# Taking two sets of filling products out of TensorE's waits in a two-block transformer kernel

### Which function is being tuned?

```
proj = h @ w_in[l]
(aq, ak, av, iq, ik, iw, bq, bf, bi, bg, cq, ckv, ckpe, gate_logits) = jnp.split(proj, split_pts, axis=-1)
o_a = dsa_attention(...)   # attention over 64 chosen keys
o_b = hgrn2_mixer(bq, bf, bi, bg, lower_bounds[l], hgrn_out_norm[l])   # the recurrence; bi are its values
q_c = (rms_norm(cq, mla_q_norm[l]) @ mla_w_qb[l])    # latent attention: queries from 384 latent columns
kv_c = (rms_norm(ckv, mla_kv_norm[l]) @ mla_w_kvb[l])
```

### What does the change do?

Two calls of `keep_warm` are deleted, with the wait for a bank that each begins with. The calls at the start of the kernel stay.

```diff
@@ -733,8 +733,6 @@
                 elif name in ("w_bi", "w_sv"):
                     n0 = BLOCKS[name[2:]]
                     if i == 0:
-                        if name == "w_bi":
-                            keep_warm(n0, 5)
                         bank_free(n0 + 1)
                     for half in range(2):
                         half_ready(g, half)
@@ -772,7 +770,6 @@
                         m.then_inc(S("part_done"), 1)
                 elif name == "w_qb":
                     if i == 0:
-                        keep_warm(BLOCKS["q_c"], 9)
                         pe.wait_ge(S("mla_split"), 1)
                     for b in range(3):
                         n = BLOCKS["q_c"] + 3 * i + b
```

### What does the profiler show before the change?

One profiled execution on the slowest core, in us unless ns is written; L12 is line 12 of the kernel. 1 busy time (PEld: TensorE's weight loads), 2 busy tenths in 40 slices (PEclk: granted clock), 3 DMA queues, 4 the chain that ended last, 5 costly groups with the idle time before them and its releaser, 6 DMA issues.

```text
span 1103.7 us, 22357 instructions
## 1 busy us (share of the span) xinstructions
PE 1074.3 (97%) x8832; PEld 1041.2 (94%) x8832; DVE 756.8 (69%) x1114; ACT 605.3 (55%) x899; POOL 65.1 (6%) x77
## 2 busy tenths in 40 slices
PE   8999999999999999999999999999789999999998
PEld 7899899899999999999999999988678999999998
DVE  6888897647776665667666667666776876666666
ACT  5447745476565454556555445455775565454553
POOL 0000000000320000110000001040000300000010
PEclk9999999999999999999999999999898999999999
DMA  6345434325555554655555456454324445554553
GB/s 247 118 160 173 153 120 153 115 99 176 185 183 199 190 190 155 204 207 178 209 190 192 156 187 224 158 191 153 115 77 141 170 186 195 195 195 164 197 206 114
DMA packets 32285, 188.19 MB, mean 171 GB/s; under 512 B 4056, under 2 KB 7520, under 8 KB 14432
## 3 DMA queue, kind: packets, MB, share of 16 engines
q1 hardware_dynamic: 31808, 186.27, 48.0%
q0 software_dynamic: 416, 1.06, 0.4%
HBM read 185.47 MB, written 1.06 MB: 169 GB/s over the span
## 4 chain that ended last, share of the span: by engine, by line
PE 87%; DVE 7%; ACT 4%; issue 2%; DVEq 0%
PE acc L603 80%; PE area_t L603 4%; PE area_a L603 3%; DVE wlo L1438 2%; ACT L1087 1%; ACT s_a L1087 1%; ACT he L1087 1%; ACT whi L1087 1%; DVE s_after L1991 0%; PE area_t L870 0%; ACT f_p L1087 0%; DVE pp L1474 0%; DVE tmp L1616 0%; ACT s_z L1087 0%; ACT n2r L1087 0%
## 5 line engine op out<-in xcount | busy, mean ns | idle before, releaser
L603 PE MATMUL acc<-hs,whi 128*128 128x256 f32 x3600 | 629.1, 279 | 5.5 <-DVE wlo L1438 4.0
L603 PEld LDWEIGHTS acc<-hs,whi 128*128 128x128 f32 x3600 | 547.1, 188 | 11.2 <-issue 8.1
L603 PE MATMUL acc<-hs,wlo 128*128 128x256 f32 x1800 | 500.3, 278 | 0.0
L1087 ACT ACTIVATE whi<-raw 128x1024 fp32r<-128x1024 f32 (+2 forms) x378 | 357.5, 981 | 164.4 <-PE acc L603 146.5
L1438 DVE TENSOR_TENSOR wlo<-raw,whi 128x1024 fp32r<-128x1024 f32 (+3 forms) x258 | 274.5, 1105 | 94.8 <-ACT whi L1087 94.0
L603 PEld LDWEIGHTS acc<-hs,wlo 128*128 128x128 f32 x1800 | 338.9, 188 | 0.2
L603 PE MATMUL acc<-hid,whi 128*128 128x256 f32 x1056 | 181.0, 277 | 0.2 <-DVE wlo L1438 0.2
L603 PEld LDWEIGHTS acc<-hid,whi 128*128 128x128 f32 x1056 | 159.4, 188 | 0.4 <-DVE wlo L1438 0.4
L603 PE MATMUL acc<-hid,wlo 128*128 128x256 f32 x528 | 146.1, 277 | 0.0
L1525 DVE TENSOR_TENSOR wlo<-raw,whi 128x1024 fp32r<-128x1024 f32 x120 | 141.1, 1218 | 4.5 <-ACT whi L1087 4.5
L1538 DVE TENSOR_TENSOR hbuf<-acc,sbuf 128x256 f32<-128x256 f32 x66 | 28.0, 424 | 115.9 <-PE acc L603 112.0
(11 more groups left out here) (316 smaller groups left out, 1077.2 us busy)
## 6 DMA issues: line engine op xcount, KB each, us to landing
raw<-in_w_gu SPq DMA_DIRECT2D x66, 1024.0 KB, 4.8
raw<-in_w_dn SPq DMA_DIRECT2D x48, 704.0 KB, 4.0
raw<-in_w_up SPq DMA_DIRECT2D x10, 1024.0 KB, 4.8
raw<-in_w_gates1b SPq DMA_DIRECT2D x8, 1024.0 KB, 4.6
raw<-in_w_out SPq DMA_DIRECT2D x8, 1024.0 KB, 4.7
raw<-in_w_qk SPq DMA_DIRECT2D x8, 1024.0 KB, 4.9
raw<-in_w_gates SPq DMA_DIRECT2D x8, 1024.0 KB, 4.8
raw<-in_w_projT_b SPq DMA_DIRECT2D x7, 1024.0 KB, 4.7
```

The lines of the kernel that those rows point to most:

```text
L603: return nc.tensor.matmul(out, w, m, start=start, stop=stop, skip_group_check=True)
L1087: return nc.scalar.activation(out, in_, f, **kw)
```

### How fast was the old version?

| | |
|---|---|
| three runs | 1103.89 us median (1102.47 to 1105.47) |
| the profiled execution's own time | 1105.51 us |
| its span | 1103.7 us |
| mean granted clock of TensorE | 0.992 |
| TensorE busy | 1074.3 us, 97% |
| VectorE busy | 756.8 us, 69% |
| ScalarE busy | 605.3 us, 55% |
| moved | 188.19 MB, 171 GB/s |

### What was predicted before the run?

The prediction took TensorE, 87% of the chain, as the bound. A gain of 0.35 us and a clock loss of 1.5 at tile 22 made +1.15, giving 1106.7 against the profiled execution and 1105.0 for the median, range 1102.4 to 1107.2.

### What happened to the run time?

New time over old: 1.0020, so close to no change.

| | before | changed |
|---|---|---|
| median of 20 runs each | 1103.9 us (1101.96 to 1106.24) | 1106.8 us (1103.17 to 1108.63) |
| the profiled execution's span | 1103.7 us | 1106.8 us |
| mean granted clock of TensorE in it | 0.992 | 0.989 |

The ratio of the changed kernel to the one before, taken from the means of the runs, is 1.0020, 95% interval 1.0013 to 1.0028: 2.2 us slower, between 1.4 and 3.1. (The medians lie 2.9 us apart.) The median is inside the stated range, and the change is within the 0.3% that the prediction called "no change", but it is a loss and not zero, and about twice the 1.1 us forecast.

A forecast was written before the change was run, and what follows sets the result against it.

The forecast's parts named there:

- Part 1: At tile 13, removing 5 products inside a wait whose end VectorE sets gains 0 by time alone, leaving 3.0 us idle.
- Part 2: At tile 21, removing 9 products (3.70 us) gains 0.35 us, as tile 22's low part then holds TensorE.
- fifth rival: Tile 22's low part is ready sooner than read and all 3.7 us are gained: 1100.2, chance 0.03.
- Part 3: TensorE's clock may fall to 0.50 behind the new waits, costing 1.5 us at tile 22, about 0.8 at tile 13.
- a short fall: Clock at 0.50 for about 3.4 us: +1.15 at tile 22 with the gain counted, about 0.8 at tile 13.
- a long one: Clock at 0.50 for some 6.8 us: -0.35 + 2.8 at tile 22, 2.1 at tile 13.
- the term of 0.8 us for tile 13: Loss reaching tile 17 if the clock falls at tile 13; ends 0.1 and 2.1, not in the forecast's sum.
- second rival: The clock falls at both tile 13 and tile 22: +1.95, 1105.8, chance 0.27.
- fourth rival: At both places the clock stays low for 6.8 us instead of 3.4: +4.55, 1108.4, chance 0.06.
- the sum of +1.95: Falls at tiles 13 and 22 by the cited rule: -0.35 + 1.5 + 0.8, instead of +1.15.

The follow-up runs named there:

- experiment 6: 18 products of ones instead of 9 ahead of tile 21, the 5 ahead of tile 13 kept, against the kernel before: ratio 1.0045 (1.0030 to 1.0060).
- experiment 5: 2 products of ones instead of 5 ahead of tile 13, the 9 ahead of tile 21 kept, against the kernel before: ratio 1.0010 (1.0000 to 1.0020).
- experiment 2: Only the 9 products ahead of tile 21 taken out, the 5 ahead of tile 13 kept, against the kernel before: ratio 1.0010 (1.0002 to 1.0019).
- experiment 4: The changed kernel measured again, and profiled once more, against the kernel before: ratio 1.0014 (1.0004 to 1.0024).

### Why the prediction held, and where it missed

**Part 1** held: no time is gained at tile 13, and it starts as before. **Part 2** held, in its mechanism and nearly in size: what came late next is tile 22's low part, the new wait is 3.12 us (3.3 forecast), and without a fall the gain is 0.32 (0.35 forecast; 0.30 to 0.32 in the three profiles with the ones moved ahead of tile 22, counted from tile 21 on). The fifth rival, all of the 3.70 us, falls with that profile; experiment 6 shows the same edge from the other side.

**Part 3** had the prices right. At tile 22 a short fall was to come to +1.15 in all, and came to +1.28, +1.17 and +1.06 (from tile 21 on); a long one to +2.45, and three came to +2.42 or +2.43. At tile 13 the short one was to cost 0.8 and cost 0.5 to 0.8, the long one 2.1 and cost 1.8 to 2.05. The way through ScalarE's high part of tile 15, the logarithm, the scan and the low part of tile 16 is in the profile after, with 1.34 us arriving where 1.4 were expected.

**The step that missed** is the choice between the cases: "in the typical execution the clock falls ahead of or in tile 22, and not at tile 13, the shorter wait". It falls at both, and by the granted clocks of the timed executions tile 13 is the surer of the two. So the term of 0.8 us for tile 13, which the forecast left out, had to stand in the sum; it measured 0.5 to 0.7 us in the four profiles with both places open. That the median still fell within the range is owed to its width, which had room for the second rival; the forecast itself was half of the measured loss. All four of these profiles show the second rival, to which I gave 0.27, and three of them its longer form at tile 22, which I had only as an end of the range and inside the fourth rival.

The error was to rank the waits of one trace by their length, 1.95 us without a fall and 2.71 with one, as if length decided, and to rank by it two waits that came out nearly alike (3.06 and 3.12 us in the profile after). Longer waits do have a fall more often. Over all fourteen profiles the wait of 1.95 to 1.97 us in the second block had one in 1 of 13, that of 2.71 to 2.73 ahead of sb_t01 in 4 of 7, those of 2.85 to 3.12 at the two places in 11 of 12, and those of 4.24 to 4.26 in all 13. But it does not decide: 2.00 us had one in experiment 5, and 1.71 or 1.72 us, with small products on both sides, in 8 of 11.

The rule of the Trainium skill ("TensorE: Matmul & The Clock Gate", section "HAM oscillation"), that an array which waits ahead of each burst begins each burst at half clock, led to the sum of +1.95 and so gave the better number: +2.2 measured, 1.4 to 3.1, and +1.95 in the first profile. The traces agree with it only in part. Behind 11 of the 12 waits of 2.85 to 3.12 us the clock fell, but behind four of these only 1.2 to 1.3 us after the work had begun, and in the first profile of experiment 2 it fell neither behind 3.12 us at tile 22 nor behind 2.71 us in the second block.

The fourth rival, both falls long, was not seen: each of its halves was, in different executions. A slow run is no sign of it: the slowest of the 20 runs of the changed kernel (1108.63, which is 4.7 over the median before, where the rival has +4.55) is the profiled one, in which both falls were short and 1.5 us came from the second block.

### What carries over to other kernels?

Before taking filler work out of a busy engine, ask what holds the engine next: here 3.7 us of work bought 0.3, as the next operand was ready no sooner, and the rest became a new wait. If a wait ahead of a dense stretch is to be kept warm, the filler belongs in the wait itself, and sized to it: 6 products ahead of tile 22 keep the clock up as 9 ahead of tile 21 did, at 0.3 us less, while 9 more ahead of tile 21 cost all their time. And don't read from one profile which waits lower the clock: take several, look at the mean granted clock of the timed executions too, and set the price of a fall, about 1.5 us of dense work for each 3.4 us at half clock, against its chance.

### What did the hardware show that I had not expected?

The clock can fall after the wait is over, when TensorE is at full work again: 1.2 us into tile 22 in the profile after, 1.3 us into tile 13 in experiment 4. And waits of the same length, in the same place, have a fall in one execution and not in another, or one of 3.4 or of 6.8 us: the wait ahead of tile 22 was 3.12 us in all seven profiles that have it, with no low stretch once, one of 3.4 us three times and one of 6.8 us three times.
